# Late expert units: POOL gathers a unit's sixteen dots in one run, between eight rows and eight rows

**Profile.** How to read it: one execution, slowest core, us unless ns; L and a number is a source line. 1 busy time by engine, 2 the same in 40 slices (tenths; PEclk the granted TensorE clock), 3 DMA queues, 4 the chain that set the end, 5 groups by cost and what they waited for, 6 DMA issues and landing times.

```text
span 3630.2 us, 39143 instructions
## 1 busy us (share of the span) xinstructions
PE 3089.5 (85%) x14724; PEld 2328.1 (64%) x14724; DVE 2503.4 (69%) x3428; ACT 1155.5 (32%) x1751; POOL 598.5 (16%) x692
## 2 busy tenths in 40 slices
PE   5699997999988998998799999899999994566555
PEld 1388884546767895567689889688787883222222
DVE  4888886765776665545664544677777884888885
ACT  1411224314215234133444544344444441111101
POOL 0000000000110000000000000111111124777771
PEclk9899999989998999999999999999999997877887
DMA  8565662242875772635444445798897995999996
GB/s 330 203 231 220 251 254 86 93 185 82 317 294 188 272 295 82 255 116 209 151 151 142 157 155 174 263 376 334 352 376 300 371 372 187 397 410 390 409 410 252
DMA packets 147254, 915.92 MB, mean 252 GB/s; under 512 B 21760, under 2 KB 30208, under 8 KB 40576
## 3 DMA queue, kind: packets, MB, share of 16 engines
q0 software_dynamic: 75776, 503.47, 36.1%
q1 hardware_dynamic: 57184, 384.82, 27.7%
q10 hardware_dynamic: 14112, 25.17, 1.8%
HBM read 884.03 MB, written 29.36 MB: 252 GB/s over the span
## 4 chain that ended last, share of the span: by engine, by line
PE 55%; DVE 19%; DMA 12%; issue 5%; POOL 3%; ACT 3%; PEld 2%; DVEq 0%; ACTq 0%; SPq 0%; PEldq 0%; POOLq 0%
PE psum L931 24%; PE psum L903 17%; PE psum L938 5%; DVE psum L1959 4%; DMA memr<-in_ada_dram 4%; DMA memr<-in_panels_dram 4%; DVE junk L1563 4%; PE psum L1077 4%; DMA memr<-in_peer_v_dram,memr 3%; DVE w_lo L1178 3%; PEld psum L931 2%; PE psum L1094 2%; POOL memh L819 2%; POOL memr L831 1%; ACT w_hi L1172 1%
## 5 line engine op out<-in xcount | busy, mean ns | idle before, releaser
L1178 DVE TENSOR_TENSOR w_lo<-memr,w_hi 128x1024 fp32r<-128x1024 f32 x614 | 738.8, 1222 | 505.7 <-ACT w_hi L1172 505.0
L1172 ACT ACTIVATE w_hi<-memr 128x1024 fp32r<-128x1024 f32 x614 | 641.4, 1056 | 984.4 <-PE psum L931 317.0
L1563 DVE CUSTOM_DVE_ANT_0 junk<-memr 128x2048 bf16<-128x2048 f32 x256 | 585.6, 2287 | 130.8 <-DMA memr<-in_ada_dram 88.9
L931 PE MATMUL psum<-h_hi,w_hi 128*128 128x512 f32 (+1 forms) x1696 | 602.2, 355 | 76.9 <-DVE h_lo L1639 55.4
L931 PE MATMUL psum<-h_hi,w_lo 128*128 128x512 f32 (+1 forms) x1696 | 590.1, 348 | 0.0
L931 PE MATMUL psum<-h_lo,w_hi 128*128 128x512 f32 (+1 forms) x1696 | 590.1, 348 | 0.0
L1116 PE MATMUL psum<-memr,memh 128*128 128x512 f32 x520 | 319.3, 772 | 256.1 <-DMA memr<-in_peer_v_dram,memr 213.0
L903 PE MATMUL psum<-w_hi,l_hi 128*128 128x512 f32 x1024 | 403.2, 394 | 30.1 <-DVE w_lo L1178 30.1
L1116 PEld LDWEIGHTS psum<-memr,memh 128*128 128x128 f32 x520 | 123.7, 249 | 451.2 <-issue 440.2
L931 PEld LDWEIGHTS psum<-h_hi,w_hi 128*128 128x128 f32 x1696 | 325.2, 192 | 129.4 <-issue 73.8
L903 PE MATMUL psum<-w_hi,l_lo 128*128 128x512 f32 x1024 | 401.9, 392 | 0.0
(11 more groups left out here) (219 smaller groups left out, 4058.0 us busy)
## 6 DMA issues: line engine op xcount, KB each, us to landing
memr<-in_panels_dram SPq DMA_DIRECT2D x339, 1024.0 KB, 7.0
memr<-in_ada_dram POOLq DMA_DIRECT2D x176, 1024.0 KB, 5.9
dots<-sq ACTq DMA_DIRECT2D x64, 256.0 KB, 6.9
memr<-in_xin_dram SPq DMA_DIRECT2D x1, 4096.0 KB, 14.0
gstore<-sq ACTq DMA_DIRECT2D x16, 256.0 KB, 3.0
memh<-gstore SPq DMA_DIRECT2D x2, 2048.0 KB, 7.3
memr<-gstore SPq DMA_DIRECT2D x2, 2048.0 KB, 10.6
memr<-in_xin_dram SPq DMA_DIRECT2D x2, 2048.0 KB, 10.2
```

The costliest lines, as they stand in the source:

```text
L931: ins = pe.matmul(bank(o["bank"])[:, 0:o["w"]], w_[:, c, :], x_[:, kc, :], start=kc == 0 and j == 0, stop=kc == DC - 1 and j == 2)
L1172: act.activation(w_hi[:, m % HALVES, :, :], slot[:, 8 * i:8 * i + 8, :], ACT.Copy).then_inc(hi_ready, 1)
L1178: dve.tensor_tensor(w_lo[:, m % HALVES, :, :], raw_panel(o["g"])[0][:, 8 * i:8 * i + 8, :], w_hi[:, m % HALVES, :, :].bitcast(F32), ALU.su ...
L1563: chain(dve.tensor_tensor_reduce(junk[:, :], w, cact[:, v_, :], 1.0, 0.0, ALU.mult, ALU.add, mod[:, a, m:m + 1]))
```

**Timings so far.**

| | before |
|---|---|
| time, median of 3 | 3617.14 us (3614.16 to 3632.73) |
| profiled execution | 3631.88 us, span 3630.2 us |
| DVE busy | 2503.4 us (69%) |
| PE busy | 3089.5 us (85%) |
| POOL busy | 598.5 us (16%) |
| stretch 3120 to 3180 us (late units): PE, DVE, ACT, POOL busy | 36.24, 52.96, 6.65, 44.06 of 60.00 us |
| the same stretch: DMA share, GB/s | 1.02, 409 |

**Reference program.**

```python
def expert_block(args):           # 128 tokens, 8 heads, 16 experts each
    hx, ex, wx = args
    ug = jnp.take(u, ex, axis=0)
    act = jax.nn.gelu(jnp.einsum('thkd,td->thk', ug, hx)) * wx
    vg = jnp.take(vt, ex, axis=0)
    return jnp.einsum('thk,thkd->td', act, vg)
```

**Modification.** Only the order in which POOL issues the late units' gathers changes. Before: 16 dots of unit 0 with its first 8 rows between them, then the rest of unit 0 with two dots per row, then dot and row in turn. After: the 16 dots of unit 0; then for each unit its rows 0 to 7, the 16 dots of the next unit in one run, and its rows 8 to 15. Waits, slots, sizes, and the other engines' programs stay.

```diff
             for j in range(TOPK):
                 dot(0, j)
-                if j % 2:
-                    row(0, j // 2)
             for m in range(LATE):
-                for j in range(TOPK // 2 if m == 0 else 0, TOPK):
-                    if m + 1 < LATE:
-                        dot(m + 1, 2 * j - TOPK if m == 0 else j)
-                        if m == 0:
-                            dot(m + 1, 2 * j - TOPK + 1)
+                for j in range(TOPK // 2):
+                    row(m, j)
+                if m + 1 < LATE:
+                    for j in range(TOPK):
+                        dot(m + 1, j)
+                for j in range(TOPK // 2, TOPK):
                     row(m, j)
```

**Outcome.** Change in run time: +3.1%.

The changed kernel takes 3728.32 us (median of 8, 3721.06 to 3737.96) against 3616.17 us before, measured again beside it: a ratio of 1.0306, 95% interval 1.0285 to 1.0327. It is 112 us slower. The profiled execution took 3731.07 us, its span 3729.3 us. One execution of an experiment further down is a slow one, 3828.64 us at a granted clock of 0.839 where its fellows show 0.918 to 0.922, and is left out of the numbers.

The account below looks back on a forecast made before the run. POOL was taken to pace the late stage, with DVE and the DMA engines nearly full; a cycle of 43.2 us against 42.0 over eleven cycles adds some 13 us, ends nearly cancelling: 3630 us, range 3602 to 3658.

Parts of the forecast that it names:

- the mechanism: Late units: POOL paces at 42.0 us a unit; a 20.0 us run without row issues breaks the row stream.
- the wait for the expert choice: Ahead of a unit's first dot: 3.77 us at worst, 8.7 us over the stretch, forecast to go.
- DVE's choice of experts: In late units, 7.5 us between two sums, forecast to fall into the row-issue gap, so DVE loses little.
- the row term: Behind a run of dots in late units: seven more rows land at 2.0 us each after the first.
- The prediction's slower case: Late units: a row keeps 2.5 us even without dots between; cycle reaches 45.5 us, time 3655 us.
- the rest of the sixteen rows' time: Late unit outside its run: landings, one 2.35 us sum and an issue make some 22 to 24 us.
- the ends cancel: Late stage's ends: the later first row and the quicker finish without dots cancel nearly.

**Why the prediction was wrong.**

The main cause: POOL issues rows and dots one at a time, 1.25 us each, and a run of sixteen dots keeps it from issuing rows for 20 us. The row transfers are at about the DMA engines' rate both before and after, 2.5 us a row, so sixteen rows need 40 us of every unit, however they are issued. When the run from 3356.16 us begins, about five rows are still to land: TensorE starts on row 2, issued at 3339.70, at 3356.38, and rows 3 to 7 come after it. The DMA engines of the changed kernel from 3356 to 3382 us, in slices of 0.65 us, show how long these last:

```profile
DMA  9999999999999999931000000000000007579999
GB/s 429 429 416 429 403 403 429 429 416 416 416 441 403 429 416 403 379 81 52 13 1 0 1 0 1 0 1 0 1 0 1 1 0 113 126 277 378 454 366 378
```

They are busy for 11 us of the run, then stand idle for some 10 us until the next rows arrive, and nothing makes that up: a unit, from its row 8 to row 8 of the next, takes 50.75 us instead of 42.04 on average. Eleven such units are 96 us of the 99 us by which the two profiled executions differ. (The medians differ by 112 us, since the profiled execution of before, 3631.88 us, lies 16 us above its median.) With the run cut into two of eight, 10 us each, the kernel took 3638.96 us, 1.0060 times the time of before instead of 1.0306; with the run left whole and ten row slots instead of eight, 3664.48 us, 1.0125 times. In the order of before ten slots changed nothing (0.9991 times), so what they bring back is the idle time.

The step that failed: the prediction held that the eight rows in flight cover 16 us of the 20 us run and that rows then follow at 2.0 us each, so that a unit grows from 42.0 to 43.2 us only. The runs show about five rows, 11 us, and 2.5 us a row; the DMA engines had no room to catch up, and a unit grew to 50.75 us.

- **Right: the mechanism.** The prediction said that POOL paces the kernel before, that the row stream would break in each run, that POOL would then wait for slots, and that the wait for the expert choice would go. All four are in the trace, with one reserve on the first: POOL's 32 issues are 40.0 us of a unit of 42.04, but so are sixteen rows at 2.5 us, so the DMA engines were as nearly full as POOL. That DVE's choice of experts falls into the gap held too, and it was of no use: DVE then waits for rows 137.7 us in 580 us, against 28.3 us in 480 us before.
- **Wrong: the size of the row term.** The prediction read 2.0 us per row from a landing of 16.5 us near the end, where it took eight rows to be outstanding. The eight were assumed. Eight slots are not eight rows in flight: some hold rows that have landed and wait for their sum. In the kernel before TensorE starts on rows 8, 11 and 14 of the last unit at 3574.39, 3581.85 and 3589.29 us, so a row lands every 2.5 us; when row 14 was issued at 3572.67 us, seven rows were on their way, the first of them nearly landed. The DMA engines of the kernel before in that very stretch, 3540 to 3600 us in slices of 1.5 us, with hardly a dot left, show the true pace:

```profile
GB/s 399 426 388 426 410 410 415 426 421 431 426 410 421 426 421 421 421 415 415 426 415 431 421 421 415 415 431 431 421 410 421 415 202 82 0 0 0 0 0 0
```

  At 420 GB/s a row of 1.049 MB takes 2.5 us. At 2.0 us sixteen rows would need 32 us of a unit of 42, and a gap could be made up; at 2.5 us they need 40. The prediction's slower case, with 2.5 us a row, had a cycle of 45.5 us (20 us of dots and its terms with 2.5 us a row, 4 + 17.5 + 2.35 + 1.25, give 45.1); it too was short.
- **Wrong: the rest of the sixteen rows' time.** Without the run, a unit was put at 23.2 us and took 31.0 us in the unit of the changed kernel that has its row 8 issued at 3325.12 us. The prediction had 4 us to the first landing, then seven rows of 2.0 us, then a DVE sum of 2.35 us for row 15 and an issue of 1.25 us, which add up to 21.6 us, a little under what it took. In the trace TensorE starts on row 8 5.5 us after its issue (3330.61), and on row 14 another 15.8 us later, 2.64 us a row. Then it works 6.4 us on row 14, and 3.3 us more pass until row 7 is out (3356.16): 5.5 + 15.8 + 6.4 + 3.3 = 31.0 us. The prediction followed row 15 on DVE; the slower hand was TensorE's, on row 14. With TensorE's rows moved one place earlier a unit still took 48.9 us (the kernel 3709.36 us), so that hand is worth about 2 us of the 8.7 by which a unit grew, and the gap stays.
- **Wrong: the ends cancel.** The prediction let the later first row and the quicker finish nearly cancel. From the first gather to row 8 of unit 0 the changed kernel takes 13.9 us longer (49.9 against 36.1 us), and the end, from row 8 of unit 11 to the end of DVE's last addition of the stage, is 5.4 us shorter (71.4 against 76.8 us). That leaves 8.5 us of loss. With the eleven units the late stage is 104 us longer; the two profiled executions differ by 99 us, since the changed one came to the stage 4.3 us earlier (3020.86 against 3025.20 us) and was 0.8 us quicker behind it.

The time of one row on TensorE varies, as these stretches of the changed kernel show, with one row each (PE, PEld, DVE, ACT, POOL busy, granted clock, DMA share, GB/s):

```profile
3330.50:3336.50 6.00, 5.80 (x8) 2.23 (x8) 4.91 (x12) 0.41 (x2) 3.53 (x4) 0.63 1.02 427
3339.00:3342.70 3.70, 3.66 (x8) 1.40 (x8) 1.34 (x1) 0.00 (x0) 1.33 (x2) 1.00 1.01 425
3346.40:3353.00 6.60, 6.41 (x8) 2.51 (x8) 4.08 (x3) 1.70 (x6) 0.94 (x1) 0.58 1.01 421
```

A row takes 3.66 us at a granted clock of 1.00 (2.4 GHz) and 6.41 us at 0.58, most of it at the lower level of 1.2 GHz. TensorE had waited 2.58 us for its row before the fast one, 14.32 and 3.78 us before the other two. The kernel before has rows of both kinds (3.67 us at 3342.92, 6.36 us at 3319.94). One of the eight matmul records of a row takes 787 ns on average in the late units of the changed kernel against 772 before, an estimate of 0.6 us for the forty of a unit, so TensorE's clock is at most a small part of what the change brought.

The Trainium skill's page "DMA: Bandwidth & Descriptors" (section "Anatomy of one DMA — SWDGE (gpsimd) path") gives a DMA issued by GpSimd about 2.0 us fixed and its bytes at 436 GB/s, an estimate of 2.4 us a row in a stream and 4.4 us for a lone one. The trace nearly agrees on the stream (about 2.5 us); it has no lone row, and the shortest landing, with the next row issued 1.25 us behind, is 5.4 us; the 2.0 us of the prediction would have been 524 GB/s, above the page's rate.

What the runs leave open: what makes a unit with runs of eight still 0.9 us longer than before (POOL waits 29.4 us in 420 us there for DVE to free slots, but that was not isolated), and how many slots would hide a run of sixteen whole, which wasn't tried beyond ten.

**What to carry to other kernels.**

A queue that issues big and small transfers in turn overlaps the issue time of the small ones with the transfer of the big ones; packing the small ones together keeps that only while the big transfers in flight last longer than the run. Before bundling, compare the run's issue time (here 20 us) with the rows in flight, counted from landings and not from slots, times the time of one (here about five of 2.5 us, of which the engines were busy 11 us). And take the time of one from the rate that the DMA view shows in a full stretch, not from a latency divided by an assumed depth.

**What the runs showed that was not expected.**

Sixteen dots, each 128 numbers of 4 bytes, hardly load the DMA engines: in the holes, while POOL issues a dot every 1.25 us, their share reads 0.02 (3318 to 3326 us). The streams with and without dots between move 410 and about 420 GB/s. A dot's price is POOL's 1.25 us of issue.
